# Expert loop: another order of TensorE's up parts and of VectorE's small operations

### What is the reference?

```python
def one_block(hb):
    qry = (hb @ w_query).reshape(t, P_HEADS, 2, P_HALF)
    ...                                   # top 16 of 128 x 128 experts for each of 8 heads
    a = jnp.einsum('td,thkd->thk', hb, expert_u[expert])
    act = gelu(a) * gate
    return jnp.einsum('thk,thkd->td', act, expert_v[expert])
```

### What was edited?

The four up chains of a step are cut into eight halves of 12 matmuls, placed at down parts 1 to 4 and 6 to 9, where before 3 or 4 parts of 3 matmuls stood ahead of every down part. On VectorE `product` stands ahead of `add`, the last `product` moves from place 9 to place 0 of the next step, `low_am` stands right behind the `add` of places 1, 3, 5 and 8, and the picks are spread otherwise over the ten places.

```diff
--- before.py
+++ after.py
@@ -1510,9 +1510,9 @@
     START = [sum(PARTS[r % NP_][1] for r in range(p)) for p in range(PHASES + 1)]
     PICKS = START[NP_]
     FIRST = [-(-NQ * n // START[PHASES]) for n in START]
-    BETWEEN = (1, 2, 1, 2, 1, 2, 2, 1, 2, 1)
-    LATE = (0, 0, 2, 2, 2, 2, 2, 2, 2, 1)
-    UPS = 2 * NG * KD
+    BETWEEN = (1, 1, 2, 1, 2, 1, 2, 1, 2, 2)
+    LATE = (0, 0, 2, 2, 2, 2, 2, 2, 2, 2)
+    HALVES = [(m + 1) * 8 // ND - m * 8 // ND for m in range(ND)]
 
     def phase_of(q):
         return max(p for p in range(PHASES) if FIRST[p] <= q)
@@ -1815,52 +1815,54 @@
             for q in range(NQ):
                 left = list(picks_of(q))
                 for m in range(ND):
-                    if q:
-                        add(q, m)
-                    if m == 2:
+                    if m == 0 and q:
+                        product(2 * q - 1, 1)
+                    elif m == 2:
                         product(2 * q, 0)
                     elif m == 4:
                         product(2 * q, 1)
                     elif m == 7:
                         product(2 * q + 1, 0)
-                    elif m == 9:
-                        product(2 * q + 1, 1)
+                    if q:
+                        add(q, m)
+                    if m == 1 and q:
+                        low_am(2 * q - 1, 1)
+                    elif m == 3:
+                        low_am(2 * q, 0)
+                    elif m == 5:
+                        low_am(2 * q, 1)
+                    elif m == 8:
+                        low_am(2 * q + 1, 0)
                     if q == FIRST[NP_] and m == 1:
                         weigh()
                     for _ in range((LATE if q in FIRST[1:] else BETWEEN)[m]):
                         if left:
                             pick(left.pop(0))
-                    if m == 0 and q:
-                        low_am(2 * q - 1, 1)
-                    elif m == 2:
-                        low_am(2 * q, 0)
-                    elif m == 5:
-                        low_am(2 * q, 1)
-                    elif m == 7:
-                        low_am(2 * q + 1, 0)
+            product(PK - 1, 1)
             for m in range(ND):
                 add(NQ, m)
-                if m == 0:
+                if m == 1:
                     low_am(PK - 1, 1)
 
         @block.tensor
         def _(pe):
             passes = ((0, 0), (0, 1), (1, 0))
 
-            def up_part(q, w):
-
-                o, g, k = w // (NG * KD), w // KD % NG, w % KD
+            def up_half(q, w):
+
+                o, g, part = w // 4, w // 2 % 2, w % 2
                 j = 2 * q + o
-                if k == 0:
+                if part == 0:
                     if g == 0:
                         pe.wait_ge(u_lo_ready, j + 1)
                     after(pe, am_lo_ready, NG * j + g - 1)
-                if isinstance(q, int) and q == 0 and w < KD:
-                    pe.wait_ge(h2_lo_ready, k + 1)
-                for n, (a, b) in enumerate(passes):
-                    last = nc.tensor.matmul(up[:, g, 0:GW], u[a][:, o, k * P:(k + 1) * P], h2[b][:, k, cols(g)],
-                                            start=(k == 0 and n == 0), stop=(k == KD - 1 and n == 2))
-                if k == KD - 1:
+                for k in range(4 * part, 4 * part + 4):
+                    if isinstance(q, int) and q == 0 and w < 2:
+                        pe.wait_ge(h2_lo_ready, k + 1)
+                    for n, (a, b) in enumerate(passes):
+                        last = nc.tensor.matmul(up[:, g, 0:GW], u[a][:, o, k * P:(k + 1) * P], h2[b][:, k, cols(g)],
+                                                start=(k == 0 and n == 0), stop=(k == KD - 1 and n == 2))
+                if part == 1:
                     last.then_inc(up_ready, 1)
 
             def down_part(q, half, m):
@@ -1880,10 +1882,12 @@
                 last.then_inc(down_ready, 1)
 
             def step(q, half, up_=True, down=True):
+                w = 0
                 for m in range(ND):
                     if up_:
-                        for w in range(UPS * m // ND, UPS * (m + 1) // ND):
-                            up_part(q, w)
+                        for _ in range(HALVES[m]):
+                            up_half(q, w)
+                            w += 1
                     if down:
                         down_part(q, half, m)
```

### Where does the old version spend its time?

How to read it: one execution, slowest core, us unless ns; L and a number is a source line. 1 busy time by engine, 2 the same in 40 slices (tenths; PEclk the granted TensorE clock), 3 DMA queues, 4 the chain that set the end, 5 groups by cost and what they waited for, 6 DMA issues and landing times.

```text
span 3720.2 us, 49546 instructions
## 1 busy us (share of the span) xinstructions
PE 3322.1 (89%) x17534; PEld 2821.5 (76%) x17534; DVE 2528.2 (68%) x5366; ACT 1079.5 (29%) x1628; POOL 1765.8 (47%) x1337
## 2 busy tenths in 40 slices
PE   7999996999987995266379999999999999999999
PEld 6888884566656885165278998998998888888888
DVE  3111103444332799799468998998998899999998
ACT  3111112334331111299422222222222222222222
POOL 0000003331300344300067888888877788788785
PEclk9999997999998998699789999999999999999999
DMA  3222215222223000045799999999999899999997
GB/s 139 92 92 96 96 54 227 72 98 89 92 71 142 14 18 7 14 138 152 222 355 326 371 364 352 367 366 355 370 357 332 321 371 360 356 365 361 352 363 279
DMA packets 338426, 833.96 MB, mean 224 GB/s; under 512 B 25856, under 2 KB 128640, under 8 KB 337024
## 3 DMA queue, kind: packets, MB, share of 16 engines
q0 software_dynamic: 129024, 469.82, 32.9%
q1 hardware_dynamic: 180768, 323.26, 25.7%
q10 hardware_dynamic: 28512, 39.52, 2.9%
HBM read 743.71 MB, written 88.80 MB: 224 GB/s over the span
## 4 chain that ended last, share of the span: by engine, by line
PE 34%; DVE 11%; issue 3%; POOL 1%; DMA 1%; ACT 0%; DVEq 0%; ACTq 0%; SPq 0%
PE exp_vp L1878 17%; PE exp_up L1861 16%; DVE exp_now L1805 8%; DVE exp_acc L1776 1%; DVE exp_up L1762 1%; DVE exp_ring L1798 1%; POOL exp_ring L1629 1%; DMA exp_u_raw<-in_u 1%; DMA exp_acc<-scratch_h2T 0%; DVE exp_am_lo L1767 0%; POOL exp_v_lo L1620 0%; POOL exp_u_lo L1615 0%; DVE exp_now L1801 0%; DVEq L1804 0%; ACT exp_u_hi L1670 0%
## 5 line engine op out<-in xcount | busy, mean ns | idle before, releaser
L1861 PE MATMUL exp_up<-exp_h_hi,exp_u_hi 128*128 128x320 f32 x2048 | 640.9, 313 | 88.2 <-POOL exp_u_lo L1615 54.6
L1629 POOL DMA_INDIRECT exp_ring<-in_u_rows,exp_eid x448 | 422.7, 944 | 472.3 <-DMA exp_eid<-scratch_eid 303.8
L1861 PE MATMUL exp_up<-exp_h_hi,exp_u_lo 128*128 128x320 f32 x2048 | 636.3, 311 | 0.0
L1861 PE MATMUL exp_up<-exp_h_lo,exp_u_hi 128*128 128x320 f32 x2048 | 635.6, 310 | 0.0
L1805 DVE SCALAR_TENSOR_TENSOR exp_now<-exp_ring,exp_dot,exp_now 128x1024 f32<-128x1024 f32 x444 | 570.0, 1284 | 17.4 <-DVE exp_now L1805 0.5
L1798 DVE CUSTOM_DVE_ANT_0 exp_ring<-exp_now,exp_ring 128x1024 f32<-128x1024 f32 x448 | 533.3, 1218 | 2.2 <-DMA exp_ring<-in_u_rows,exp_eid 1.1
L1776 DVE TENSOR_TENSOR exp_acc<-exp_acc,exp_vp 128x512 f32<-128x512 f32 x640 | 436.8, 683 | 134.7 <-PE exp_vp L1878 130.0
L1629 POOL DMA_INDIRECT exp_ring<-in_v,exp_eid x448 | 422.2, 942 | 187.9 <-issue 86.9
L1878 PE MATMUL exp_vp<-exp_v_hi,exp_am_hi 128*128 128x512 f32 x1280 | 505.5, 395 | 6.2 <-POOL exp_v_lo L1620 6.2
L1878 PE MATMUL exp_vp<-exp_v_hi,exp_am_lo 128*128 128x512 f32 x1280 | 506.6, 396 | 0.0
L1878 PE MATMUL exp_vp<-exp_v_lo,exp_am_hi 128*128 128x512 f32 x1280 | 500.1, 391 | 0.0
(11 more groups left out here) (200 smaller groups left out, 5258.8 us busy)
## 6 DMA issues: line engine op xcount, KB each, us to landing
exp_u_raw<-in_u SPq DMA_DIRECT2D x128, 512.0 KB, 8.4
exp_v_raw<-in_v SPq DMA_DIRECT2D x128, 512.0 KB, 5.2
scratch_gates<-spr_g SPq DMA_DIRECT2D x5, 8192.0 KB, 30.3
exp_gt<-scratch_gates SPq DMA_DIRECT2D x128, 320.0 KB, 6.7
scratch_z<-prj_zo ACTq DMA_DIRECT2D x33, 768.0 KB, 3.5
prj_w_raw<-in_w_in SPq DMA_DIRECT2D x44, 512.0 KB, 4.3
mix_zg<-scratch_z SPq DMA_DIRECT2D x9, 1024.0 KB, 5.4
rt_wq<-in_w_q SPq DMA_DIRECT2D x4, 2048.0 KB, 17.9
```

Of the source, the lines that this page charges most:

```text
L1629: nc.gpsimd.indirect_dma_start(out=ring[:, n % RING, :], out_offset=None, in_=d["u_rows"] if n < PICKS else d["v"], in_offset=bass.Indirec ...
L1861: last = nc.tensor.matmul(up[:, g, 0:GW], u[a][:, o, k * P:(k + 1) * P], h2[b][:, k, cols(g)], start=(k == 0 and n == 0), stop=(k == KD - ...
```

### What were the times without the change?

| what | value |
|---|---|
| median of 3 runs | 3718.72 us (3717.11 to 3721.98) |
| profiled execution: own time, span | 3721.98 us, 3720.2 us |
| busy over the span: TensorE, VectorE, GpSimd, ScalarE | 89%, 68%, 47%, 29% |
| expert stage, 2400 to 2600 us: TensorE idle | 2.6 of 200 us, 1099 matmuls |
| the same, 3200 to 3400 us | 4.3 of 200 us, 1085 matmuls |
| VectorE busy in these two windows | 181.9 and 189.3 of 200 us |
| granted TensorE clock in both | 1.00 |

### What did the forecast say?

TensorE was taken as the bound of the expert loop's 64 steps, at least 27.9 us each, so only its stalls could move: -15 + 6 + 5 = -4 us, giving 3715 us, range 3698 to 3737.

### Did it help?

Slower: a run takes 1.4% more time than it did.

The changed kernel took 3771.93 us (3770.89 to 3775.63) against 3718.81 us before (median of four): ratio 1.0144, 95% interval 1.0127 to 1.0162, so 53 us slower. The work is the same; over 2000 to 3600 us TensorE issued 8469 matmuls where it had issued 8719.

The account below looks back on a forecast made before the run.

Parts of the forecast that it names:

- The gain at the fourth up chain: Expert loop, fourth up chain of a step: its wait for am_lo nearly goes, 0.25 us a step, -15 us in all.
- The wait on v_lo in ordinary steps: Down part 0 wants v_lo 1.31 us sooner, the eleventh pick delays it; slack 1.7 us to none, 0.1 us a step, +6 us.
- The steps that begin a phase: The 7 steps that begin a phase, already late, lose 0.7 us more each, +5 us.
- The way to the slower side: v_lo holds down part 0 by 0.5 us in every step, +32 us in place of +6, 3741 us; slower 0.28.

### Why was the prediction wrong?

The prediction was 3715 us, 3698 to 3737, with faster and no change equally likely; the time was 3771.93 us, slower by 53 us. The main cause of the measured outcome is TensorE's wait for GpSimd's `v_lo` (the low half of the `v` weights, made by `split_v`) at the first down part of a step. By the spacing of TensorE's matmuls the start of that part loses 78 us over the stage where it had lost 7, and with `v_lo` moved ahead of two fetches in GpSimd's queue and nothing else touched, the changed kernel took 3690.21 us, 82 us less.

The forecast added up -15 us at the fourth up chain, +6 us on `v_lo` in every step and +5 us in the steps that begin a phase. The count gives -34.2 us at the fourth chain, +39.4 us at the first down part of ordinary steps, +31.5 us there in the steps that begin a phase and those behind them, and +16.6 us elsewhere: 53.3 us.

- **The gain at the fourth up chain.** It was forecast that this chain's wait for `am_lo` nearly goes, worth 15 us. It went altogether, and was worth 34.2 us: 15.0 in ordinary steps, as counted, and 19.2 in the steps that begin a phase (7 of the 64, which take their picks later) and those behind them, which were not counted.
- **The wait on v_lo in ordinary steps, the step of the prediction that failed: its largest mis-sized term.** The wait was named: down part 0 loses the 1.31 us of up parts ahead of it, and the later picks delay `v_lo`. The forecast had `v_lo` 27.5 us into the step, 0.3 us later by the eleventh pick, with no slack left, and wrote 0.1 us a step, 6 us in all. By the traces (medians, from the step's first matmul to the end of `v_lo`) it was 27.7 us before in the first half of the loop and 28.0 in the second, and 28.2 and 28.7 after: later by 0.5 and 0.7 us, not 0.3. Nor was it the eleventh pick in the first half: GpSimd waited there for the third and the sixth, and the eleventh held it in the second half alone, by some 0.3 us. TensorE's own work is 27.84 us a step, and 0.23 us pass from the end of `v_lo` to the matmul, which the forecast did not have. So an ordinary step is 0.6 us longer than its work in the first half and 1.1 us in the second; 0.51 and 0.98 us of that is the wait at down part 0 (39.5 us over the stage, with a few ordinary steps that wait longer), and 0.10 us the matmul behind it, which starts late. A sum whose slack is zero to a tenth of a microsecond can't give a wait to a tenth; an error of 0.4 us on 27.8, times 48 such steps, is 19 us.
- **The steps that begin a phase.** 0.7 us more each was forecast, 5 us in all. `v_lo` comes 32 us or more into these steps with either order, so what TensorE did sooner gained nothing there. In those of the first half the 1.31 us of up parts that used to fill the wait, and the 1.36 us that the fourth chain had waited, became idle time: one wait of 3.8 us in place of two of 1.4 and 1.6. In the second half 2.6 to 3.8 us at the fourth chain became 4.0 to 5.2 us at down part 0. With the steps behind them, the start of down part 0 loses 38.5 us, against 7.0.
- **A cost that was not in the sum.** The other 16.6 us: some 6 us are the matmuls that start 0.10 us late behind a wait (63 of them), and most of the rest lies in the matmuls right behind the long waits, where TensorE's clock was low, as the clock below shows.
- **The way to the slower side.** It was named as a wait on `v_lo` of 0.5 us in every step, 3741 us. That is the way the time went; its size was the first half's alone, and the steps that begin a phase were not in it.

The parts of the change were told apart. With only TensorE's new order the kernel took 3721.74 us, the same as before: ordinary steps lose 2 us on `v_lo` over the stage, and the steps that begin a phase lose the gain. With only VectorE's new order and picks it took 3746.32 us, but mostly by another wait, 0.6 us a step on `am_lo` at the second chain; the start of down part 0 lost 2.7 us in ordinary steps, in steps that this wait made 0.6 us longer. The changed kernel with the picks spread as before took 3730.62 us, 41 us less than the changed kernel and 9 us more than with TensorE's new order alone, which is the price of VectorE's other moves. So in ordinary steps most of the wait on `v_lo` needs both the earlier demand and the later picks; in the steps that begin a phase the earlier demand alone makes it.

The Trainium skill, Perfetto Trace Analysis, section "Optimization Strategy", says to take the gaps of the engine that limits a regime, find what updates the semaphore it waits on, and make that start sooner. The runs agree: `v_lo`, some 2.5 us sooner, was worth 82 us.

The Trainium skill, Perfetto Trace Analysis, section "Identifying the Most-Contended Engine", takes occupancy as a fair measure of how close GpSimd is to its roofline. The traces here point to less room than that: GpSimd shows 166 of 200 us busy when `v_lo` comes sooner, yet two fetches in a row that wait for nothing start 1.24 us apart with 0.94 us recorded; whether GpSimd works in the other 0.30 us is not shown. By those spacings ten fetches at 1.24 us, four at 0.95 us (a split behind them) and four splits at 2.58 us make 26.5 us of a step of 27.84 us, an estimate from that run's timeline: 95%, not 83%.

### What carries over to other kernels?

When work is moved away from the front of a step, list every wait at that front, and find for each releaser when it comes, in each half and in the irregular steps apart; here the freed bank wait was worth 34 us and the uncovered one 71 us. Where two engines meet within a few tenths of a microsecond in every iteration, forecast a range of waits and multiply it by the iterations. An in-order queue that mixes work for two consumers can be reordered for the one that waits: two fetches put behind `v_lo` turned 53 us of loss into 30 us of gain.

### What did the runs show of the hardware?

TensorE's clock fell around the long waits. Windows of the changed kernel around a wait of 3.59 us for `v_lo` that ended at 2305.2 us (length, busy time and matmuls of TensorE, granted clock, DMA share, GB/s):

```profile
2301.40:2305.20 3.80, 0.21 (x2) 1.00 0.98 372
2305.20:2306.70 1.50, 1.50 (x6) 0.97 0.98 377
2306.70:2310.00 3.30, 3.30 (x14) 0.50 0.91 286
2310.00:2313.00 3.00, 3.00 (x19) 1.00 0.98 353
```

TensorE stood still for most of 2301.4 to 2305.2, worked through one down part at nearly full clock (0.97), and was then granted 0.50, the lower level of 1.2 GHz, for about 3.3 us; up matmuls started 0.27 us apart in place of 0.146, some 1.5 us lost. The kernel before, in the same step, waited 1.42 us by its record and kept a granted clock of 1.00 behind it (window 2299.7 to 2304 us). By the traces' record of the clock the changed kernel has nine such stretches behind step 0, 37.5 us in all, each beginning between 3.0 us ahead of and 1.4 us behind the end of a wait of 2.0 to 5.2 us at down part 0. The kernel before has three, 10.2 us in all, at waits of 2.6 to 3.8 us of the fourth chain; another of its waits of 2.6 us has none, nor has one of 3.6 us at the first down part of step 1 of the changed kernel.

The Trainium skill, TensorE: Matmul & The Clock Gate, section "What's actually happening", has the same two levels, 1.2 GHz after idling and 2.4 GHz after work, and the trace agrees with both.

In the changed kernel 58 of the 63 first matmuls that waited for `v_lo` were recorded with 0.49 us in place of 0.39 to 0.40, and the next one started 0.10 us later than in a burst, at a granted clock of 1.00. The other five met a granted clock of 0.50, with 0.75 to 0.79 us.
